# First operands of both output projections taken into the stage ahead, and mLSTM scores as three products of parts

**Profiler page.** The page is one execution under the profiler, slowest core; times in us unless marked ns, Lnnn a source line. Parts: engine busy times, 40 slices in busy tenths (PEclk is TensorE's granted clock), DMA queues, the critical chain, the costliest instruction groups (busy, mean ns, idle before and its releaser), DMA issues. The chain is left out here.

```text
span 3593.2 us, 44826 instructions
## 1 busy us (share of the span) xinstructions
PE 3433.5 (96%) x16726; PEld 2783.1 (77%) x16726; DVE 1628.4 (45%) x3011; ACT 1425.9 (40%) x2491; POOL 690.8 (19%) x495
## 2 busy tenths in 40 slices
PE   7999999979899999899799999999999989997998
PEld 5788888867688888788587878788888857775887
DVE  4899999436565656411403232222323314444311
ACT  4233332143276666400325545455562234443200
POOL 4122122120210110032321111111102122221231
PEclk9999999999899999999899999999999999998999
DMA  4333332276411211542323232323223443323532
GB/s 125 88 89 88 98 98 83 76 225 200 155 44 37 55 43 40 169 129 82 105 81 103 90 109 72 119 75 113 72 84 123 164 150 91 106 85 99 177 100 65
DMA packets 436742, 368.80 MB, mean 103 GB/s; under 512 B 73721, under 2 KB 373113, under 8 KB 436529
## 3 DMA queue, kind: packets, MB, share of 16 engines
q1 hardware_dynamic: 351088, 271.55, 26.2%
q10 hardware_dynamic: 85440, 94.39, 7.5%
HBM read 238.11 MB, written 127.75 MB: 102 GB/s over the span
## 5 line engine op out<-in xcount | busy, mean ns | idle before, releaser
L2690 PE MATMUL of_ring<-of_hhi,of_whi 128*128 128x512 f32 x1368 | 552.2, 404 | 2.3 <-POOL of_hlo L2272 1.3
L2692 PE MATMUL of_ring<-of_hhi,of_wlo 128*128 128x512 f32 x1368 | 536.3, 392 | 0.0
L2691 PE MATMUL of_ring<-of_hlo,of_whi 128*128 128x512 f32 x1368 | 534.6, 391 | 0.0
L2263 POOL TENSOR_TENSOR of_wlo<-of_wraw,of_whi 128x1024 fp32r<-128x1024 f32 x57 | 143.4, 2516 | 932.1 <-ACT of_whi L2296 932.1
L2690 PEld LDWEIGHTS of_ring<-of_hhi,of_whi 128*128 128x128 f32 x1368 | 257.9, 189 | 68.0 <-issue 15.4
L781 PE MATMUL ef_ring<-ef_hhi,ef_whi 128*128 128x512 f32 x744 | 298.4, 401 | 3.7 <-POOL ef_hlo L340 2.5
L2692 PEld LDWEIGHTS of_ring<-of_hhi,of_wlo 128*128 128x128 f32 x1368 | 257.8, 188 | 55.7
L2342 ACT ACTIVATE of_stage<-of_ring 128x512 f32<-128x512 f32 x219 | 127.2, 596 | 433.1 <-PE of_ring L2692 432.2
L2691 PEld LDWEIGHTS of_ring<-of_hlo,of_whi 128*128 128x128 f32 x1368 | 258.3, 189 | 49.5
L783 PE MATMUL ef_ring<-ef_hhi,ef_wlo 128*128 128x512 f32 x744 | 291.0, 391 | 0.0
L782 PE MATMUL ef_ring<-ef_hlo,ef_whi 128*128 128x512 f32 x744 | 290.3, 390 | 0.0
(11 more groups left out here) (401 smaller groups left out, 7455.7 us busy)
## 6 DMA issues: line engine op xcount, KB each, us to landing
of_wraw<-o_w_in SPq DMA_DIRECT2D x56, 512.0 KB, 3.9
ef_wraw<-e_w_in SPq DMA_DIRECT2D x29, 512.0 KB, 4.2
s_tmo<-of_stage ACTq DMA_DIRECT2D x48, 256.0 KB, 2.3
eo_raw<-s_yt SPq DMA_DIRECT2D x18, 512.0 KB, 5.5
oo_raw<-s_yt SPq DMA_DIRECT2D x18, 512.0 KB, 5.1
eo_raw<-e_w_out SPq DMA_DIRECT2D x16, 512.0 KB, 5.4
oo_raw<-o_w_out SPq DMA_DIRECT2D x16, 512.0 KB, 5.2
s_uc<-ef_stage ACTq DMA_DIRECT2D x24, 256.0 KB, 2.6
```

The lines of the kernel that those rows point to most:

```text
L2263: pool.tensor_tensor(wlo[k % 2][:, :, :], wraw[:, :, :], whi[k % 2][:, :, :].bitcast(F32), ALU.subtract).then_inc(wlo_done, 1)
L2690: pe.matmul(out, ah, hhi[:, f, tc], start=(f == 0), stop=False)
L2691: pe.matmul(out, ah, hlo[:, f, tc], start=False, stop=False)
L2692: mm = pe.matmul(out, al, hhi[:, f, tc], start=False, stop=(f == KT - 1))
```

**Timings so far.**

- median of 3 runs: 3597.59 us
- range of the 3 runs: 3594.78 to 3600.36 us
- the profiled execution's own time: 3594.78 us
- its span in the profile: 3593.2 us
- TensorE busy (PE): 3433.5 us, 96%
- TensorE weight loads (PEld): 2783.1 us, 77%
- VectorE busy (DVE): 1628.4 us, 45%
- ScalarE busy (ACT): 1425.9 us, 40%
- GpSimd busy (POOL): 690.8 us, 19%
- mean granted TensorE clock: 0.98 of full speed

**Task.**

```python
def _even_mixer(...):
    ...
    y_a = g * sigmoid(g @ w_glu) * silu(z_a)
    y_b = _mla(c_q, c_kv, k_rope, ...) * silu(z_b)          # attention, 8 heads
    return concatenate([y_a, y_b], -1) @ w_out              # 2048 x 1024

def _odd_mixer(...):
    ...
    a = silu(conv + conv_b)                                 # 4 heads of 256
    q = einsum('blhd,hde->bhle', a, w_q)
    k = einsum('blhd,hde->bhle', a, w_k) * 256 ** -0.5
    h_f, h_b = _mlstm_dir(q, k, v, i_f, ...), ...           # both directions
    y_c = sigmoid(o_c) * _head_rms(h_f + h_b) * silu(z_c)
    y_d = _head_rms(o_f + o_b) * silu(z_d)                  # GLA branch
    return concatenate([y_c, y_d], -1) @ w_out

# inside _mlstm_dir
    s = einsum('bhtd,bhsd->bhts', qb, kb) * exp(d - m_t)    # the scores
    num = einsum('bhts,bhsv->bhtv', s, vb) + ...

# each layer:  x = x + rms(mixer(rms(x)))
```

**Patch.**

`FirstPass` holds what the first pass of an output projection needs: the buffers of slice 0, the buffers of the first three token tiles, two of the three raw buffers, and the semaphores. It is laid out over memory at the start of the stage ahead: in attention over the latents and weights of the per-head projections, in mLSTM over q, k and the split projection input. Once the last projection (attention) or the last score (mLSTM) is done, SyncE loads slices 0 and 1 there, and ScalarE and VectorE split slice 0; the output projection starts with slice 1 on those engines and loads from slice 2 on. The odd projection takes its slices in another order: those of the GLA half first. In mLSTM q and k are now kept as high and low parts, the high part evicted by ScalarE and the low part by VectorE, each ring bank is free after the second of the two, and a score is three fp32r products. The input `a` has two chunk buffers in place of three, its third chunk is loaded later, and VectorE makes the first low parts of weight and input at the start of mLSTM, which GpSimd made before.

```diff
+                    if n == STEPS - 6:
+                        sp.wait_ge(pj_mm, len(made))
+                        for i in range(2):
+                            ahead.load(sp, i)
...
+                    if n == STEPS - 2:
+                        ahead.high(act, 0)
...
+                    if n == STEPS - 2:
+                        ahead.low(dve, 0)
...
+class FirstPass:
+    NT1 = 3
     KO = 2 * D // P
-    NT1 = 3
+    def __init__(self, nc, outer, tag, w_out, yt, even):
+        self.w = w_out.rearrange("(k p) n -> p k n", p=P)
+        self.wg = w_out.rearrange("(k g c) n -> k c g n", g=8, c=GC)
+        self.yt = yt.rearrange("(k p) t -> p k t", p=P)
+        self.even = even
+        self.order = list(range(self.KO)) if even else [(k + KT) % self.KO for k in range(self.KO)]
+        with Stage(nc, tag) as s:
+            self.whi, self.wlo = ([s.sb(x, [P, D], F32R)] for x in ("whi0", "wlo0"))
+            self.yhi = s.sb("yhi", [P, 3, self.KO, P], F32R)
+            self.ylo = s.sb("ylo", [P, 3, self.KO, P], F32R)
+            self.raw = [s.sb(f"raw{u}", [P, D]) for u in range(2)]
+            self.xt = [s.sb("xt0", [P, D])]
+        self.bytes = 4 * (2 * D + 2 * 3 * self.KO * P + 3 * D)
+        self.raw_in = [outer.sem(f"raw_in{u}") for u in range(3)]
+        self.p_in = [outer.sem(f"p_in{u}") for u in range(4)]
+        self.whi_done, self.wlo_done, self.phi_done, self.plo_done = (
+            outer.sem(x) for x in ("whi_done", "wlo_done", "phi_done", "plo_done"))
+    def piece(self, i):
+        return self.xt[i // 2 % 2][:, i % 2 * 512:i % 2 * 512 + self.NT1 * P].rearrange("p (u t) -> p u t", u=self.NT1)
+    def load(self, sp, i):
+        k = self.order[i]
+        if i >= 3:
+            sp.wait_ge(self.wlo_done, i - 2)
+        sp.dma_start(self.raw[i % 3][:, :], self.wg[k] if self.even and k < KT else self.w[:, k, :]).then_inc(self.raw_in[i % 3], 16)
+        if i >= 4:
+            sp.wait_ge(self.plo_done, i - 3)
+        sp.dma_start(self.piece(i), self.yt[:, k, 0:self.NT1 * P].rearrange("p (u t) -> p u t", u=self.NT1)).then_inc(self.p_in[i % 4], 16)
+    def high(self, act, i):
+        act.wait_ge(self.raw_in[i % 3], 16 * (i // 3 + 1))
+        act.activation(self.whi[i][:, :], self.raw[i % 3][:, :], ACT.Copy).then_inc(self.whi_done, 1)
+        act.wait_ge(self.p_in[i % 4], 16 * (i // 4 + 1))
+        act.activation(self.yhi[:, :, self.order[i], :], self.piece(i), ACT.Copy).then_inc(self.phi_done, 1)
+    def low(self, dve, i):
+        k = self.order[i]
+        dve.wait_ge(self.whi_done, i + 1)
+        dve.tensor_tensor(self.wlo[i][:, :], self.raw[i % 3][:, :], self.whi[i][:, :].bitcast(F32), ALU.subtract).then_inc(self.wlo_done, 1)
+        dve.wait_ge(self.phi_done, i + 1)
+        dve.tensor_tensor(self.ylo[:, :, k, :], self.piece(i), self.yhi[:, :, k, :].bitcast(F32), ALU.subtract).then_inc(self.plo_done, 1)
+def out_projection(nc, d, tag, pre, post, segments, even):
...
-        whi = s.sb("whi", [P, KO, D], F32R)
-        wlo = s.sb("wlo", [P, KO, D], F32R)
-        raw = [s.sb(f"raw{u}", [P, D]) for u in range(3)]
-        yhi = s.sb("yhi", [P, 3, KO, P], F32R)
-        ylo = s.sb("ylo", [P, 3, KO, P], F32R)
-        xt = [s.sb(f"xt{u}", [P, D]) for u in range(2)]
+        s.sb("ahead", [P, pre.bytes // 4])
+        whr, wlr = (s.sb(x, [P, KO - 1, D], F32R) for x in ("whi", "wlo"))
+        pre.whi += [whr[:, k, :] for k in range(KO - 1)]
+        pre.wlo += [wlr[:, k, :] for k in range(KO - 1)]
+        pre.raw.append(s.sb("raw2", [P, D]))
+        pre.xt.append(s.sb("xt1", [P, D]))
+        whi, wlo, raw, yhi, ylo, xt = pre.whi, pre.wlo, pre.raw, pre.yhi, pre.ylo, pre.xt
...
-                    weight(k)
-                    first_tokens(k)
-                    if k == 2:
+                for i in range(2, KO):
+                    pre.load(sp, i)
+                    if i == 4:
                         sp.dma_start(gain[:, :], post.partition_broadcast(P)).then_inc(const_in, 16)
...
+                for i in range(1, KO):
+                    pre.high(act, i)
...
+                for i in range(1, KO):
+                    pre.low(dve, i)
...
-                def product(u, k, h):
-                    c = slice(h * 512, (h + 1) * 512)
-                    pe.matmul(acc[u][:, c], yhi[:, u, k, :], whi[:, k, c], start=(k == 0), stop=False)
-                    pe.matmul(acc[u][:, c], yhi[:, u, k, :], wlo[:, k, c], start=False, stop=False)
-                    return pe.matmul(acc[u][:, c], ylo[:, u, k, :], whi[:, k, c], start=False, stop=(k == KO - 1))
+                def product(u, i, h):
+                    c, k = slice(h * 512, (h + 1) * 512), order[i]
+                    pe.matmul(acc[u][:, c], yhi[:, u, k, :], whi[i][:, c], start=(i == 0), stop=False)
+                    pe.matmul(acc[u][:, c], yhi[:, u, k, :], wlo[i][:, c], start=False, stop=False)
+                    return pe.matmul(acc[u][:, c], ylo[:, u, k, :], whi[i][:, c], start=False, stop=(i == KO - 1))
...
-    attention(nc, d)
-    even_out_projection(nc, d)
+    with Stage(nc, "ex") as across:
+        ahead = FirstPass(nc, across, "ew", d["e_w_out"], d["yt"], True)
+        attention(nc, d, ahead)
+        even_out_projection(nc, d, ahead)
...
+        qh, ql, kh, kl = (s.sb(x, [P, 2, T], F32R) for x in ("qh", "ql", "kh", "kl"))
+        ahi, alo = s.sb("ahi", [P, 2, T], F32R), s.sb("alo", [P, 2, T], F32R)
+        assert ahead.bytes <= 4 * 6 * 2 * T
+        a = [s.sb(f"a{u}", [P, 2, 512]) for u in range(2)]
...
                 def a_load(h, i):
-                    c = chunk[i]
-                    if h:
-                        sp.wait_ge(ahi_done, 3 * (h - 1) + i + 1)
-                        sp.wait_ge(alo_done, 3 * (h - 1) + i + 1)
-                    sp.dma_start(a[:, :, c * 512:(c + 1) * 512],
-                                 d["uc"][h * MD:(h + 1) * MD, c * 512:(c + 1) * 512].rearrange("(k p) t -> p k t", p=P)).then_inc(a_in[c], 16)
+                    c, n = chunk[i], 3 * h + i
+                    if n >= 2:
+                        sp.wait_ge(ahi_done, n - 1)
+                        if n == 2:
+                            sp.wait_ge(first_lo, 2)
+                        else:
+                            sp.wait_ge(alo_done, n - 2)
+                    sp.dma_start(a[n % 2][:, :, :],
+                                 d["uc"][h * MD:(h + 1) * MD, c * 512:(c + 1) * 512].rearrange("(k p) t -> p k t", p=P)).then_inc(a_in[n % 2], 16)
 
...
+                a_load(0, 2)
...
+                        a_load(h + 1, 2)
                         v_load(h + 1, 0)
+                    else:
+                        sp.wait_ge(s_mm, ns_)
+                        for i in range(2):
+                            ahead.load(sp, i)
...
-                    pool.wait_ge(whi_done, h + 1)
                     if h:
+                        pool.wait_ge(whi_done, h + 1)
                         pool.wait_ge(grp_done, 12 * h)
-                    pool.tensor_tensor(wlo[:, :, :], wraw[:, :, :], whi[:, :, :].bitcast(F32), ALU.subtract).then_inc(wlo_done, 1)
+                        pool.tensor_tensor(wlo[:, :, :], wraw[:, :, :], whi[:, :, :].bitcast(F32), ALU.subtract).then_inc(wlo_done, 1)
                     for i, c in enumerate(chunk):
+                        if h == 0 and i == 0:
+                            continue
                         t = slice(c * 512, (c + 1) * 512)
                         pool.wait_ge(ahi_done, 3 * h + i + 1)
-                        pool.tensor_tensor(alo[:, :, t], a[:, :, t], ahi[:, :, t].bitcast(F32), ALU.subtract).then_inc(alo_done, 1)
+                        pool.tensor_tensor(alo[:, :, t], a[(3 * h + i) % 2][:, :, :], ahi[:, :, t].bitcast(F32), ALU.subtract).then_inc(alo_done, 1)
...
-                    for c in chunk:
-                        t = slice(c * 512, (c + 1) * 512)
-                        act.wait_ge(a_in[c], 16 * (h + 1))
-                        act.activation(ahi[:, :, t], a[:, :, t], ACT.Copy).then_inc(ahi_done, 1)
+                    for i, c in enumerate(chunk):
+                        n, t = 3 * h + i, slice(c * 512, (c + 1) * 512)
+                        act.wait_ge(a_in[n % 2], 16 * (n // 2 + 1))
+                        act.activation(ahi[:, :, t], a[n % 2][:, :, :], ACT.Copy).then_inc(ahi_done, 1)
...
-                    act.activation((k_ if qk else q)[:, m, c * 512:(c + 1) * 512], ring[slot["p", h, g] % 4][:, :], ACT.Copy,
-                                   scale=MD ** -0.5 if qk else 1.0).then_inc(ev_done, 1)
+                    act.activation((kh if qk else qh)[:, m, c * 512:(c + 1) * 512], ring[slot["p", h, g] % 4][:, :], ACT.Copy,
+                                   scale=MD ** -0.5 if qk else 1.0).then_inc(eh_done, 1)
...
+                        if g == NH * MH - 8:
+                            ahead.high(act, 0)
...
+                def first_low():
+                    t = slice(chunk[0] * 512, (chunk[0] + 1) * 512)
```

(121 more changed lines are left out.)

**Estimate beforehand.** TensorE was taken to bound every stage the change touches, until ScalarE is next. The terms -32 + 3 - 6.6 - 5.5 + 1.5 gave -40 us, so 3558 us, range 3548 to 3574.

**After the run.** Faster: a run takes 0.53% less time than it did.

| | before | after |
|---|---|---|
| median | 3600.06 us (5 runs, 3594.78 to 3600.76) | 3579.12 us (5 runs, 3576.37 to 3584.72) |
| ratio to before | | 0.9947, 95% interval 0.9935 to 0.9958 |
| span of the profiled execution | 3593.2 us | 3577.5 us |

The kernel became faster by 20.9 us between the medians, where 40 were forecast; the time lies above the forecast range. The two profiled executions lie only 15.7 us apart, because they also differ where nothing was changed: attention begins at 906.9 us in one and at 912.4 in the other. From attention's first matmul to the end they lie 21.2 us apart.

A forecast was written before the change was run, and what follows sets the result against it.

The forecast's parts named there:

- three products in place of fp32, less what ScalarE gives back: mLSTM scores: 160 fall from 140.0 to 108 us, 32 us less, of which about 3 us are given back.
- wait ahead of the odd projection: TensorE's 12.9 us wait before the odd output projection loses 6.6 us of load and conversion.
- wait ahead of the even projection: TensorE's 10.2 us wait before the even output projection loses 5.5 us.
- splitting the first slice (slice 0) in attention's tail: Attention's latency-bound tail: a 1.04 us copy and one a third its size on ScalarE cost an estimated 1.5 us.
- opening of mLSTM: mLSTM's start: first low parts about 2 us earlier, but third chunk loaded late and banks freed later; no net gain.
- the remaining 6.6 us, load and conversion, go: Odd output projection: of TensorE's 12.9 us wait, 6.3 us before the first load stay and 6.6 us go.
- ScalarE keeps its 22 us a head under the 27 us that TensorE then needs: mLSTM scores: ScalarE stays below TensorE, but not everywhere; exponential buffers and short blocks give back about 3 us.
- VectorE's low parts would hold the ring of banks: mLSTM's 48 projections: TensorE waits an estimated 1.3 us at each, +62, about 3620 us; slower given chance 0.03.

**Why the prediction missed.**

The kernel became faster because mLSTM's scores, as three fp32r products in place of plain fp32, took 20.5 us less in the four heads together; the loads taken ahead gave next to nothing. So the direction was right, but 40 us were forecast and 20.9 came. Two steps of the sum failed, by 9.8 and by 8.5 us. What the two traces show, term by term:

| term of the sum | forecast us | measured us |
|---|---|---|
| three products in place of fp32, less what ScalarE gives back | -32 + 3 | -20.5 |
| wait ahead of the odd projection | -6.6 | -1.5 |
| wait ahead of the even projection | -5.5 | -0.8 |
| splitting the first slice (slice 0) in attention's tail | +1.5 | +2.3 |
| opening of mLSTM | 0 | -1.1 |
| rest of attention, not in the sum | | +1.8 |
| outputs of mLSTM's last head, not in the sum | | +1.7 |

From attention's start on the two traces differ by 21.2 us; of the 3.1 us that the table leaves, 2.5 lie in the odd input projection, which the change leaves alone.

**The failed step on the projections** was "the remaining 6.6 us, load and conversion, go", with 5.5 us for the even one. It took what ended TensorE's wait for all that stood in it. Loads and conversion did go, but a second occupant of the same time had been hidden under them: after each stage TensorE itself clears the stage's semaphores one by one, 41 after mLSTM from 3298.2 to 3302.9 us and 53 after attention from 1472.7 to 1478.9. Before the change it had done so while the loads ran, and had been through only 1.9 and 1.2 us ahead of its first matmul (3317.1 and 3318.98; 1469.2 and 1470.41). With the operands ready ahead, the clears became the path: of the 12.1 us that were forecast only 2.3 came. That is shown from three sides. With the clears of these two stages moved to GpSimd, which had nothing to do there, the changed kernel fell from 3579.1 to 3567.1 us, and TensorE's two waits from 11.4 and 9.4 us to 7.1 and 2.8; together they were then 13.2 us shorter than before the change, near the 12.1 forecast. The same move in the kernel before changed nothing (3599.8 us, ratio 1.0007, interval 0.9997 to 1.0016). And with the first weight and input slices loaded and split in the projections again, and the scores kept in three products, the kernel took 3580.6 us, the same as the whole change within the uncertainty of either.

**The failed step on the scores** was "ScalarE keeps its 22 us a head under the 27 us that TensorE then needs", with 3 us given back: 8.0 us were given back, and 3.5 of the 32 us were never there. The 3.5 us are the price of a plain fp32 score. The busy time gave 875 ns, but the stretch of head 0, 34.3 us for 40 of them, gives 858: the busy time is a union that counts each run of matmuls to its modelled end, and so takes in time of the transposes that stand between them. Three products cost 680 ns by the same measure, as forecast (677). So the most that was there was 40 x 4 x 0.178 = 28.5 us, not 32. Head 0 gave its full share, 7.1 us. Heads 1 to 3 gave 4.5 each, because their stretch holds more of ScalarE than the 22 us read from head 0: the end of the head before, with squares, a root, scalings and three loads of its function tables, makes 26.75 us of work in a stretch of 30.75. It stands early, so that the exponentials come late with which VectorE must multiply the scores to free the four PSUM banks that TensorE writes them to. With the root made a copy, which takes those table loads out, TensorE no longer stopped, each of these stretches fell from 30.7 to 28.4 us and the kernel from 3579.1 to 3568.1 us. The Trainium skill, page "ScalarE: Activation LUTs", section "What ACT_TABLE_LOAD costs", states about 1283 ns for a table load and about 1380 ns more of drain at every switch. The trace agrees on the load, 1.28 us. It shows no such drain here: the operation ahead ends at 3032.87, the load starts at 3032.88, and the exponentials follow at 3034.18; the measurement decides.

**The smaller terms.** It was feared that VectorE's low parts would hold the ring of banks at each of the 48 projections of mLSTM. That did not come true: in heads 1 to 3 the twelve projections with their transposes take 18.48 us, where they took 18.52. The opening of mLSTM was worth 1.1 us, near the forecast zero. There, too, the clears now come last, which was not tried apart: VectorE's first low part of the input ends at 2925.93, TensorE's 79 clears of the stage ahead run to 2926.4, and its first matmul starts at 2926.52. The price of the split in attention's tail was 2.3 us and not 1.5: the same matmul of the tail starts 7.25 us later than before at 1450.2 and 9.6 us later at 1464.7, and without the split there this step is absent. The forecast counted ScalarE's two copies; VectorE's two low parts (1.22 and 0.55 us) also stand ahead of a reciprocal of attention's sums, and TensorE waits 2.06 us behind it.

**What stays open.** Attention is also 1.8 us longer ahead of its tail, most of it in the projections of the first 80 us, in the same order of instructions. In two more traces with the whole change (clears moved, root copied) it is 1.7 and 1.6 us, and in the kernel before with the clears moved 0.1. It is longer in the kernel with the scores alone too (556.5 us from first to last matmul, 553.0 before), so the loads and splits ahead do not make it. The change moves this stage's tensors in memory; whether that is the cause was not tried.

**What to carry to other kernels.**

When a change takes away what ends a wait, look for what else the waiting engine does in that time, its sequencer's own instructions too, since the next occupant sets the new end: here a prefetch was worth 1.5 us, not measurable, until the semaphore clears left TensorE, and 12 us more then. Before a stage's bounding engine is made faster, read the second engine's load in the fullest repetition of the stage and not in the first, and see when its work arrives: 22 us in the first head, under 27, hid 26.75 us in the next, with the worst part at the front. The function tables that alternate in mLSTM, three loads of 1.28 us in the scores of each later head, did not stop TensorE in the plain fp32 scores, 35.2 us a head; with the three products they cost 2.3 us a head, since the scores took 28.4 us without them and 30.7 with them.

**What the runs showed of the hardware.**

- A semaphore clear shows 56 ns but takes about 117 ns of TensorE's time: 41 of them start between 3298.2 and 3302.9 us. On GpSimd the same 41 started 73 ns apart, from 3290.7 to 3293.6 us.
- In the outputs of mLSTM's last head TensorE waits 2.34 us in both kernels. Before, the granted clock stayed at 1.00; after, it was 0.66 over the five us behind the wait, in part at the lower of its two levels, and matmuls took up to 637 ns there in place of 384. This is the 1.7 us in the table. The clock fell in all three traces that have both the scores as three products and the root, each behind a wait of 2.34 us. It stayed at 1.00 in both traces with plain fp32 scores, behind the same wait, and with the root made a copy, where the wait was 1.27 us. Why it fell after the one kind of scores and not after the other was not tried. The window of the kernel after:

```profile
3275.00:3280.00 5.00, 4.95 (x18) 3.98 (x19) 2.12 (x8) 1.71 (x6) 0.16 (x1) 0.66 0.40 110
```
